# Issuing the gather of the next expert block first, with its list of slots read one block further ahead

## The chip, the cores and the metric

One core of a Trainium2 chip runs the whole kernel. The metric is device time in microseconds (us), and three runs of the kernel before took 1669.04 to 1670.67 us, 1669.05 in the median. The engines named here are TensorE (PE in the profile, its weight loads PEld), VectorE (DVE), ScalarE (ACT), GpSimd (POOL) and SyncE (SP, which issues most transfers).

## The reference, cut to what matters

The reference is one layer of a hybrid decoder: a normalisation, one input projection, a gated short convolution beside a Mamba-2 scan, an output projection, and then a mixture of experts. The change is in the mixture alone:

```
logits = xt @ router_w + router_b                 # 512 tokens, 32 experts
top_vals, top_idx = top_k(logits, 4); gates = softmax(top_vals)
# sort the 2048 (token, expert) pairs by expert, cut each expert's list into blocks
def run_block(tok, g, e):
    xb = xt[tok]                                   # gather of rows
    gu = xb @ w_gate_up[e] + b_gate_up[e]
    glu = minimum(gu[:, :1024], 7); lin = clip(gu[:, 1024:], -7, 7)
    act = glu * sigmoid(1.702 * glu) * (lin + 1)
    return (act @ w_down[e] + b_down[e]) * g
out = zeros.at[slot_tok].add(yb)                   # back to the tokens
```

## The kernel before, in words

The first 500 us are the projections, the scan and the router. GpSimd then scatters each pair's token number and output row into a table in DRAM, `slot_table`, with one stretch of slots for each expert. A loop over blocks follows, at most 96 slots each. Its count `n_blocks` is read at run time; in the profiled execution it is 32, one block for each of the 32 experts. Every engine runs its own loop over the blocks, and semaphores keep them in step.

In a block TensorE works through 12 pieces of weights, 1 MB each, held in 12 slots: eight for the gate and up product (L1415 to L1421) and four for the down product (L1422 to L1428). SP refills each slot as soon as TensorE has passed it, for the block after (`pieces`, L403). VectorE does two halves of SwiGLU per block (`swiglu`, L1094 to L1118), the first after piece 3 and the second after piece 7, with a sigmoid on ScalarE for each. Then it waits for the gathered rows of the next block (`x_in`) and transposes them into `xT` (`x_transposed`, L1077 to L1081). TensorE waits for that transpose (`xT_ready`) at the head of each block. ScalarE copies a block's finished output from PSUM to `y_sb` (L721) once TensorE has done piece 11 and once `y_room` says that the earlier output has left `y_sb`.

GpSimd handles the rows. `list_rows` (L503) issues four small reads of the slot list, one to each group of 32 partitions, into `idx_raw`; `lane_rows` (L509) adds a lane's offset and writes `idx_next`; `gather` (L512) issues three indirect transfers, called its parts here, from the normalised rows in DRAM into `xg`; `scatter` (L519) issues three from `y_sb` to the expert rows in DRAM, by `idx_now`. `hold` (L470) is a list of semaphore waits and one count. In the kernel before, iteration j reads the list of block j + 1, waits for it, adds, waits until block j's rows have been transposed, gathers block j + 1, waits for block j's output, scatters it, waits until the scatter has landed, and copies `idx_next` to `idx_now`. All of it is in the order of GpSimd's one instruction queue. Ahead of the loop the same steps are done once for block 0.

Of the kernel before, what the change touches and what calls it, by code (L numbers as in the profile page):

```python
# [33 lines left out]
ds = bass.ds  # L34
# [12 lines left out]
EXPERTS, TOPK = 32, 4  # L47
# [3 lines left out]
BLOCK = 96  # L51
BLOCKS_MAX = -(-SEQ // BLOCK)
CAPACITY = BLOCKS_MAX * BLOCK
# [7 lines left out]
LANES, LANE = 4, 32  # L61
GRANULES = BLOCK // LANE
# [41 lines left out]
def build(nc, xT_d, xrow_d, par_d, wdt_d, win_d, wout_d, rows_d, rw_d, rb_d, moe_d, bgu_d, bd_d, out_d):  # L104
    ctx = ExitStack()
    with ctx:
        def sem(name):
            return ctx.enter_context(nc.semaphore(name))

        def sb(name, shape, dt=F32):  # L110
            return ctx.enter_context(nc.sbuf_tensor(name, shape, dt))
# [30 lines left out]
        def view(region, at, *shape):  # L142
# [92 lines left out]
        blocks = sb("blocks", [P, 2 * LIST + 6], I32)  # L235
# [37 lines left out]
        idx_in, idx_moved, x_in, xT_ready, lane_ready = (  # L273
            sem("idx_in"), sem("idx_moved"), sem("x_in"), sem("xT_ready"), sem("lane_ready"))
# [4 lines left out]
        y_ready, y_free_moe, y_out, y_room = sem("y_ready"), sem("y_free_moe"), sem("y_out"), sem("y_room")  # L279
# [156 lines left out]
        def _(pool):  # L436
# [33 lines left out]
            def hold(*waits):  # L470

                for sem, value in waits:
                    pool.wait_ge(sem, value)
                pool.sem_inc(pool_passed, 1)
# [28 lines left out]
            def list_rows(base):  # L503

                for l in range(LANES):
                    pool.dma_start(idx_raw[l * LANE:(l + 1) * LANE, :],  # L506
                                   table_d[ds(base, BLOCK), :].rearrange("(r g) t -> r (g t)", g=GRANULES)).then_inc(idx_in, 16)

            def lane_rows():  # L509
                return g.tensor_tensor(idx_next[:, :], idx_raw[:, :], lane_off[:, :], ALU.add)  # L510

            def gather():  # L512
                for n in range(GRANULES):
                    g.indirect_dma_start(out=xg[:, n, :], out_offset=None, in_=n2_parts,  # L514
                                         in_offset=bass.IndirectOffsetOnAxis(
                                             ap=idx_next[:, 2 * n:2 * n + 1].bitcast(U32), axis=0),
                                         bounds_check=SEQ * LANES - 1, oob_is_err=False).then_inc(x_in, 16)

            def scatter():  # L519
                for n in range(GRANULES):  # L520
                    g.indirect_dma_start(out=yk_parts, in_=y_sb[:, n, :], in_offset=None,  # L521
                                         out_offset=bass.IndirectOffsetOnAxis(
                                             ap=idx_now[:, 2 * n + 1:2 * n + 2].bitcast(U32), axis=0),
                                         bounds_check=TOPK * SEQ * LANES - 1, oob_is_err=False).then_inc(y_out, 16)
# [6 lines left out]
            gather()  # L531
            pool.wait_ge(list_in, 16)
            n_blocks = pool.value_load(blocks[0:1, 2 * LIST + 4:2 * LIST + 5], min_val=EXPERTS, max_val=LIST - 1)
            pool.wait_ge(x_in, 16 * GRANULES)
            g.tensor_copy(idx_now[:, :], idx_next[:, :]).then_inc(idx_moved, 1)
            pool.wait_ge(idx_moved, 2)
            pool.sem_inc(y_room, 1)
            with pool.Fori(0, n_blocks) as j:

                base = pool.value_load(blocks[0:1, ds(2 * j + 2, 1)], min_val=0, max_val=EXPERTS * CAPACITY - BLOCK)  # L540
                list_rows(base)
                hold((idx_in, j * (16 * LANES) + 32 * LANES))
                lane_rows().then_inc(idx_moved, 1)
                hold((idx_moved, j * 2 + 3), (xT_ready, j + 1))
                gather()

                hold((y_ready, j + 1))
                scatter()
                hold((y_out, j * (16 * GRANULES) + 16 * GRANULES), (x_in, j * (16 * GRANULES) + 32 * GRANULES))
                pool.sem_inc(y_room, 1)  # L550
                g.tensor_copy(idx_now[:, :], idx_next[:, :]).then_inc(idx_moved, 1)
                hold((idx_moved, j * 2 + 4))

        @block.scalar
        def _(act):
# [950 lines left out]
```

## Time and profile before

| what | value |
|---|---|
| median of three runs | 1669.05 us (1669.04 to 1670.67) |
| the profiled execution's own time | 1669.67 us |
| its span, from first to last instruction | 1668.1 us |
| mean granted TensorE clock, share of full | 0.968 |
| busy: TensorE, weight loads, VectorE, ScalarE, GpSimd | 93%, 73%, 38%, 17%, 19% |
| DMA moved | 478.80 MB, 287 GB/s in the mean |
| transfers of expert weights | 384 of 1 MB, 6.8 us from issue to landing in the median |

A share is an engine's busy time over the span. It doesn't say whether other work hides it: the waits and the order in time do. In the rows below, times are from the start of the span.

### The profile page before, as it was taken

The numbers are of one execution on the slowest core, as the hardware profiler recorded it, in microseconds if no ns is written. First come the engines' busy times: TensorE is split into PE (matmuls) and PEld (weight loads), VectorE is DVE, ScalarE is ACT, GpSimd is POOL, SyncE is SP. The second block draws the span as 40 slices with busy tenths as digits, with TensorE's granted clock in tenths as the row PEclk, the third lists the DMA queues.
The fourth block names the chain that finished last, engine by engine and source line by source line (L and its number), as shares of the span: only waits on it lengthen the run. The fifth ranks groups of instructions, "written<-read, shape, count | busy, mean of one in ns | idle before, by whom it ended". The sixth has DMA issues, their size and how long they took to land.

```text
span 1668.1 us, 50092 instructions
## 1 busy us (share of the span) xinstructions
PE 1553.6 (93%) x21227; PEld 1219.8 (73%) x21227; DVE 626.2 (38%) x1336; ACT 284.6 (17%) x385; POOL 312.4 (19%) x439
## 2 busy tenths in 40 slices
PE   6898999999992999999999999999999999999992
PEld 4897888874451777788787787878787787777760
DVE  5666889862123223222222222222222222222227
ACT  5543333341111000100001000100010000100011
POOL 1000000000023122222222222222222222222220
PEclk9998999999995999999999999999999999999995
DMA  3222222334252999999999999999999999999926
GB/s 113 80 77 97 102 101 101 151 126 177 95 188 59 369 396 382 383 391 389 393 384 384 383 383 389 378 393 389 393 378 387 388 392 373 405 392 386 382 100 252
DMA packets 80425, 478.80 MB, mean 287 GB/s; under 512 B 17122, under 2 KB 17706, under 8 KB 26258
## 3 DMA queue, kind: packets, MB, share of 16 engines
q1 hardware_dynamic: 66258, 461.13, 71.0%
q0 software_dynamic: 14144, 17.37, 3.0%
q8 instruction: 14, 0.23, 0.1%
q14 instruction: 9, 0.07, 0.0%
HBM read 469.95 MB, written 16.97 MB: 292 GB/s over the span
## 4 chain that ended last, share of the span: by engine, by line
PE 63%; issue 2%; DVE 2%; DMA 2%; POOL 1%; ACT 0%; POOLq 0%; ACTq 0%; SPq 0%
PE bank L1397 62%; PE bank L1437 1%; DVE reg_b L1139 1%; DVE reg_x L1139 1%; DMA moe_f<-n_scratch,idx_next 1%; DMA idx_raw<-slot_table 0%; DMA expert_rows<-moe_f,idx_now 0%; POOL idx_raw L506 0%; POOL slot_table L493 0%; POOL moe_f L514 0%; DVE reg_x L1156 0%; DVE reg_b L1156 0%; DMA reg_x<-in_b_down 0%; DVE moe_f L1080 0%; POOL expert_rows L521 0%
## 5 line engine op out<-in xcount | busy, mean ns | idle before, releaser
L1397 PE MATMUL bank<-ring,moe_f 128*32 128x256 f32 x18432 | 1063.5, 380 | 32.2 <-DVE moe_f L1080 14.1
L1397 PEld LDWEIGHTS bank<-ring,moe_f 128*32 128x32 f32 x18432 | 843.3, 110 | 252.5 <-issue 114.6
L1103 DVE STREAM_TRANSPOSE moe_f<-bank 128x384 f32<-128x384 f32 x64 | 37.3, 583 | 672.6 <-PE bank L1397 643.4
L1169 PE MATMUL bank<-n_hi,w_hi 128*128 128x264 f32 (+2 forms) x640 | 198.9, 311 | 7.0 <-DVE w_lo L763 6.3
L1169 PE MATMUL bank<-n_lo,w_hi 128*128 128x264 f32 (+2 forms) x640 | 196.2, 307 | 0.0
L1169 PE MATMUL bank<-n_hi,w_lo 128*128 128x264 f32 (+2 forms) x640 | 196.0, 306 | 0.0
L521 POOL DMA_INDIRECT expert_rows<-moe_f,idx_now x96 | 96.4, 1005 | 382.2 <-ACT moe_f L721 362.7
L718 ACT ACTIVATE moe_f<-moe_f 128x384 f32<-128x384 f32 x64 | 33.5, 523 | 689.5 <-DVE moe_f L1106 591.0
L1169 PEld LDWEIGHTS bank<-n_hi,w_hi 128*128 128x128 f32 x640 | 121.2, 189 | 15.8 <-issue 9.3
L1169 PEld LDWEIGHTS bank<-n_lo,w_hi 128*128 128x128 f32 x640 | 121.3, 190 | 5.7 <-issue 0.5
L1169 PEld LDWEIGHTS bank<-n_hi,w_lo 128*128 128x128 f32 x640 | 121.3, 189 | 5.5
L514 POOL DMA_INDIRECT moe_f<-n_scratch,idx_next x99 | 104.0, 1051 | 54.9 <-POOL idx_next L510 31.5
L1299 PE MATMUL bank<-ring,reg_vcs 128*128 128x512 f32 x256 | 111.7, 594 | 0.0
L1299 PEld LDWEIGHTS bank<-ring,reg_vcs 128*128 128x128 f32 x256 | 48.0, 190 | 57.7 <-issue 57.7
L506 POOL DMA_DIRECT2D idx_raw<-slot_table x132 | 70.1, 552 | 60.5 <-issue 60.5
L721 ACT COPY moe_f<-bank 128x768 f32<-128x768 f32 x32 | 25.6, 800 | 303.0 <-PE bank L1397 303.0
L1080 DVE STREAM_TRANSPOSE moe_f<-moe_f 128x768 f32<-128x768 f32 x33 | 32.3, 977 | 117.3 <-DMA moe_f<-n_scratch,idx_next 117.3
L763 DVE TENSOR_TENSOR w_lo<-ring,w_hi 128x1024 fp32r<-128x1024 f32 x48 | 58.4, 1219 | 14.7 <-ACT w_hi L577 14.7
L577 ACT CAST w_hi<-ring 128x1024 fp32r<-128x1024 f32 x48 | 50.5, 1054 | 50.8 <-PE bank L1169 50.7
L493 POOL DMA_INDIRECT slot_table<-val,pos_i x16 | 15.7, 979 | 226.4 <-DVE pos_i L1026 222.7
L1106 DVE TENSOR_SCALAR moe_f<-moe_f 128x96 f32<-128x96 f32 x256 | 52.7, 272 | 10.2 <-DVE moe_f L1103 5.5
L1111 DVE TENSOR_SCALAR moe_f<-moe_f 128x96 f32<-128x96 f32 x256 | 52.9, 277 | 9.4
(208 smaller groups left out, 812.5 us busy)
## 6 DMA issues: line engine op xcount, KB each, us to landing
ring<-in_moe SPq DMA_DIRECT2D x384, 1024.0 KB, 6.8
ring<-in_w_in SPq DMA_DIRECT2D x24, 1024.0 KB, 6.2
ring<-in_w_out SPq DMA_DIRECT2D x10, 1024.0 KB, 7.2
ring<-acs_scratch SPq DMA_DIRECT2D x4, 1024.0 KB, 6.8
ring<-expert_rows SPq DMA_DIRECT2D x4, 1024.0 KB, 6.4
ring<-expert_rows SPq DMA_DIRECT2D x2, 2048.0 KB, 13.9
reg_vcs<-in_xT SPq DMA_DIRECT2D x4, 528.0 KB, 7.2
idx_raw<-slot_table POOLq DMA_DIRECT2D x132, 0.8 KB, 4.8
```

Source lines behind the costliest of these rows:

```text
L506: pool.dma_start(idx_raw[l * LANE:(l + 1) * LANE, :], table_d[ds(base, BLOCK), :].rearrange("(r g) t -> r (g t)", g=GRANULES)).then_inc(id ...
L514: g.indirect_dma_start(out=xg[:, n, :], out_offset=None, in_=n2_parts, in_offset=bass.IndirectOffsetOnAxis(ap=idx_next[:, 2 * n:2 * n + 1] ...
L521: g.indirect_dma_start(out=yk_parts, in_=y_sb[:, n, :], in_offset=None, out_offset=bass.IndirectOffsetOnAxis(ap=idx_now[:, 2 * n + 1:2 * n ...
L577: a.copy(w_hi[:, n % 2, :], slot(s)[:, t * KC * P:(t + 1) * KC * P]).then_inc(wh_ready, 1)
L718: a.activation(sig, glu, ACT.Sigmoid, scale=ALPHA).then_inc(sig_ready, 1)
L763: v.tensor_tensor(w_lo[:, n % 2, :], slot(s)[:, t * KC * P:(t + 1) * KC * P], w_hi[:, n % 2, :].bitcast(F32), ALU.subtract).then_inc(wl_re ...
L1103: v.transpose(glu.rearrange("p b (g r) -> p g b r", g=GRANULES), gate).then_inc(gate_raw, 1)
L1106: ins = v.tensor_scalar(glu[:, b, :], glu[:, b, :], bias_col(0, b), LIMIT, ALU.add, ALU.min)
L1111: ins = v.tensor_scalar(up[:, b, :], up[:, b, :], bias_col(1, b), 1.0 - LIMIT, ALU.add, ALU.max)
L1169: ins = mm(out, w[:, n % 2, c * P:(c + 1) * P], x[:, c, first:first + width], start=c == 0 and m == 0, stop=c == KC - 1 and m == 2)
L1299: ins = mm(bank[:, 2 * m + hf, :], y[:, (2 * r + e) % KC, m * P:(m + 1) * P], slot(s)[:, e * D + hf * 512:e * D + (hf + 1) * 512], start=f ...
L1397: ins = mm(out[l * LANE:(l + 1) * LANE, g * QUARTER:(g + 1) * QUARTER], x[:, at, g * LANE:(g + 1) * LANE], w[:, l * QUARTER:(l + 1) * QUAR ...
```

## The change

The gather becomes the first thing in an iteration on GpSimd. For that, iteration j finds the sum `idx_next` of block j + 1 ready, and reads the list of block j + 2 behind the gather. The addition moves to the end of the iteration, behind the landing of the scatter and the copy to `idx_now`. Before the loop the list of block 1 is read and added in addition; it always begins at slot `CAPACITY`.

```
             n_blocks = pool.value_load(blocks[0:1, 2 * LIST + 4:2 * LIST + 5], min_val=EXPERTS, max_val=LIST - 1)
+            list_rows(CAPACITY)
             pool.wait_ge(x_in, 16 * GRANULES)
             g.tensor_copy(idx_now[:, :], idx_next[:, :]).then_inc(idx_moved, 1)
             pool.wait_ge(idx_moved, 2)
+            pool.wait_ge(idx_in, 32 * LANES)
+            lane_rows().then_inc(idx_moved, 1)
+            pool.wait_ge(idx_moved, 3)
             pool.sem_inc(y_room, 1)
             with pool.Fori(0, n_blocks) as j:
 
-                base = pool.value_load(blocks[0:1, ds(2 * j + 2, 1)], min_val=0, max_val=EXPERTS * CAPACITY - BLOCK)
+                hold((xT_ready, j + 1))
+                gather()
+                base = pool.value_load(blocks[0:1, ds(2 * j + 4, 1)], min_val=0, max_val=EXPERTS * CAPACITY - BLOCK)
                 list_rows(base)
-                hold((idx_in, j * (16 * LANES) + 32 * LANES))
-                lane_rows().then_inc(idx_moved, 1)
-                hold((idx_moved, j * 2 + 3), (xT_ready, j + 1))
-                gather()
 
                 hold((y_ready, j + 1))
                 scatter()
-                hold((y_out, j * (16 * GRANULES) + 16 * GRANULES), (x_in, j * (16 * GRANULES) + 32 * GRANULES))
+                hold((idx_in, j * (16 * LANES) + 48 * LANES), (x_in, j * (16 * GRANULES) + 32 * GRANULES),
+                     (y_out, j * (16 * GRANULES) + 16 * GRANULES))
                 pool.sem_inc(y_room, 1)
                 g.tensor_copy(idx_now[:, :], idx_next[:, :]).then_inc(idx_moved, 1)
                 hold((idx_moved, j * 2 + 4))
+                lane_rows().then_inc(idx_moved, 1)
+                hold((idx_moved, j * 2 + 5))
```

## Rows read from the trace of the kernel before

**Rows 1.** The page, busy time: engine, us (share of span) x instructions.

```profile
PE 1553.6 (93%) x21227; PEld 1219.8 (73%) x21227; DVE 626.2 (38%) x1336; ACT 284.6 (17%) x385; POOL 312.4 (19%) x439
```

**Rows 2.** Waits, 571 to 1586 us: engine, line <- releaser: us, times, longest.

```profile
DVE moe_f L1080 <- DMA moe_f<-n_scratch,idx_next: 105.2, 28, 6.9
...
PEld bank L1397 <- issue: 95.1, 178, 2.0
```

**Rows 3.** Waits of SP's queue, 480 to 1620 us.

```profile
SPq L327 <- PE bank L1397: 763.1, 353, 18.0
```

**Rows 4.** Timeline of one block, with the last block's copy: start, us, what [idle before].

```profile
605.66 0.80 ACT L721 COPY moe_f<-bank 128x768 f32<-128x768 f32 x1 [8.96 <-PE bank L1397]
...
616.64 0.19 POOL L551 COPY idx_now<-idx_next 128x6 int32<-128x6 int32 x1 [5.67 <-DMA expert_rows<-moe_f,idx_now]
617.08 0.58 DVE L1103 STREAM_TRANSPOSE moe_f<-bank 128x384 f32<-128x384 f32 x1 [14.31 <-PE bank L1397]
...
618.53 2.14 POOL L506 DMA_DIRECT2D idx_raw<-slot_table  x4 [1.70 <-issue]
...
625.70 0.19 POOL L510 TENSOR_TENSOR idx_next<-idx_raw,lane_off 128x6 int32<-128x6 int32 x1 [5.02 <-DMA idx_raw<-slot_table]
626.88 1.09 POOL L514 DMA_INDIRECT moe_f<-n_scratch,idx_next  x1 [0.99 <-POOL idx_next L510]
627.44 0.58 DVE L1103 STREAM_TRANSPOSE moe_f<-bank 128x384 f32<-128x384 f32 x1 [6.17 <-PE bank L1397]
...
629.62 1.00 POOL L514 DMA_INDIRECT moe_f<-n_scratch,idx_next  x1 [0.30 <-issue]
...
635.63 0.98 DVE L1080 STREAM_TRANSPOSE moe_f<-moe_f 128x768 f32<-128x768 f32 x1 [3.82 <-DMA moe_f<-n_scratch,idx_next]
639.34 0.80 ACT L721 COPY moe_f<-bank 128x768 f32<-128x768 f32 x1 [9.73 <-PE bank L1397]
...
1620.26 0.80 ACT L721 COPY moe_f<-bank 128x768 f32<-128x768 f32 x1 [8.34 <-PE bank L1397]
```

**Rows 5.** Timeline of the weight loads in the same block, behind the gather.

```profile
629.71 0.14 PEld L1397 LDWEIGHTS bank<-ring,moe_f 128*32 128x32 f32 x3 [0.59 <-issue]
630.46 0.13 PEld L1397 LDWEIGHTS bank<-ring,moe_f 128*32 128x32 f32 x2 [0.61 <-issue]
631.22 8.81 PEld L1397 LDWEIGHTS bank<-ring,moe_f 128*32 128x32 f32 x167 [0.62 <-issue]
```

**Rows 6.** Busy time by stretch: stretch us, each engine (instructions), clock, DMA share, GB/s.

```profile
618.53:624.80 6.27, 6.27 (x124) 4.92 (x117) 2.53 (x8) 0.52 (x1) 2.14 (x4) 1.00 1.00 413
...
629.71:631.90 2.19, 1.91 (x18) 0.90 (x21) 2.03 (x6) 0.00 (x0) 0.91 (x1) 1.00 0.94 361
```

**Rows 7.** Timeline around the block that starts late, GpSimd, weight loads and TensorE.

```profile
1375.46 1.04 POOL L514 DMA_INDIRECT moe_f<-n_scratch,idx_next  x1 [2.42 <-issue]
...
1378.29 4.49 PEld L1397 LDWEIGHTS bank<-ring,moe_f 128*32 128x32 f32 x85 [0.43 <-issue]
...
1384.75 3.54 PE L1397 MATMUL bank<-ring,moe_f 128*32 128x256 f32 x59 [1.49 <-DVE moe_f L1080]
```

**Rows 8.** Timeline of the next block, weight loads and VectorE.

```profile
1405.32 0.17 PEld L1397 LDWEIGHTS bank<-ring,moe_f 128*32 128x32 f32 x5 [0.24 <-issue]
1406.07 0.19 PEld L1397 LDWEIGHTS bank<-ring,moe_f 128*32 128x32 f32 x5 [0.59 <-issue]
1406.83 13.16 PEld L1397 LDWEIGHTS bank<-ring,moe_f 128*32 128x32 f32 x248 [0.57 <-issue]
...
1407.96 0.58 DVE L1103 STREAM_TRANSPOSE moe_f<-bank 128x384 f32<-128x384 f32 x1 [7.25 <-PE bank L1397]
```

**Rows 9.** DMA queues, 571 to 1586 us: queue, packets, MB, share of 16 engines.

```profile
q8 instruction: 1, 0.02, 0.0%
```

**Rows 10.** Timeline at the two ends of the expert stage.

```profile
533.11 1.00 POOL L514 DMA_INDIRECT moe_f<-n_scratch,idx_next  x1 [0.31 <-issue]
...
1622.66 12.87 PE L1437 MATMUL bank<-reg_x,reg_a 32*128 32x512 f32 x16 [2.51 <-DMA reg_x<-in_b_down]
```

## The prediction

> **What bounds the kernel now.** I read the page first, then the waits of the expert stage, then single blocks engine by engine. TensorE is busy for 93% of the span [rows 1], so a gain has to appear as less TensorE idle time or as faster issue. The expert stage is 32 blocks. The copy of a block's output by ScalarE (L721) marks each block's end: from 605.66 to 1620.26 there are 30 blocks, 33.82 us each [rows 4]. The weights are not late: the queue of SP spends 763.1 us waiting for TensorE to release a slot [rows 3], and a slot is needed again only 12 pieces later. So transfers of weights follow TensorE, and TensorE sets the end.
>
> Who keeps TensorE from issuing? Of waits that the profile can name, between 571 and 1586 us, VectorE waits 105.2 us (28 times) for the gather before its transpose L1080 [rows 2]. That looks like the gain to be had, but it isn't on the path by itself: in the block that ends at 639.34 the transpose starts at 635.63 and takes 0.98, so it is done at 636.61. TensorE wants it when the block ends, about 2.7 us later [rows 4]. VectorE's wait is hidden. Only once in the stretch is it not: ahead of the block that starts at 1384.75 TensorE waits 1.49 us for the transpose. There GpSimd had paused 2.42 us between the first and the second part of the gather, which used up the slack (both in [rows 7]).
>
> The larger loss has no named releaser: the weight loads of TensorE stand still for "issue", 95.1 us in 178 pieces [rows 2], some 3.2 us for each of the 30 blocks. In one block they are easy to place. The gather is issued at 626.88, its third part at 629.62 [rows 4], and three gaps of 0.59, 0.61 and 0.62 stand at 629.71, 630.46 and 631.22 [rows 5]: 1.82 us per gather. In 629.71 to 631.90 TensorE begins 21 weight loads in 2.19 us, 9.6 per us, but 117 in 6.27 us, 18.7 per us, in 618.53 to 624.80 [rows 6]. The scatter has three such gaps of its own, which the change leaves where they are. The gaps come 2.83 us after the first part is issued, and they depend on how many parts follow closely: after the lone first part in the late block there is none, after the two that follow its pause one of 0.43 us [rows 7], after three in a row 1.82 [rows 5]. They follow GpSimd's issuing, not TensorE's place in its program. So for this change I ask two things: does the gather get early enough to save the late block, and does the new order on GpSimd change the gaps?
>
> **The gather, moved up.** In the block shown, GpSimd's copy of the slots (L551) starts at 616.64. Then come the four reads of the list at 618.53, their landing, the add L510 at 625.70, and the first gather at 626.88 [rows 4]. After the change the add follows the copy at once. From the add's start to the first gather takes 626.88 - 625.70 = 1.18; with 0.3 for the copy and its wait and 0.3 for the turn of the loop (estimates, both parts of the 1.89 us that now lie between the start of the copy and that of the reads) the gather starts near 616.64 + 1.8 = 618.4, 8.5 us earlier. The wait for xT_ready that the gather stands behind was met by the transpose of the previous block, long before. Its three parts take 629.62 - 626.88 + 1.00 = 3.74 and land 635.63 - 630.62 = 5.0 later [rows 4], so near 627.2. VectorE is free at 635.63 - 3.82 = 631.81 [rows 4], and the transpose then runs without a wait and is done 6.2 us or more before TensorE wants it, against 2.7 now. What is late next in a block is nothing on this chain: the transpose is bound by VectorE's own SwiGLU, which needs piece 7.
>
> Gain on the path: the 1.49 us of the late block, and no more, as no other block of the stretch waits. Against it, GpSimd's pause there had split the gather, which spared gaps of 1.82 - 0.43 = 1.39 us. If the pause goes, so does this saving. The term lies between -1.5 and -0.1; I take -1.0, since a pause that stays somewhere in GpSimd's program still splits something but now delays nobody.
>
> **The list, one block further ahead.** Four reads (2.14 us at 618.53 [rows 4]) and one load of a register stay in each block, only behind the gather. They start near 622.4 to 623.7 and are over by 625.9. The scatter, next on GpSimd, needs the block's output: 639.34 + 0.80 [rows 4]. That leaves 14 us. The reads land 625.70 - 618.53 = 7.2 after their start, near 631, and are first waited for behind the landing of the scatter, near 650. The new wait for idx_in is therefore met on arrival, and what queues behind it (y_room, the copy, the add) is not held. y_room is still given before the copy and is wanted only at the next block's end. Its direct cost is 0.
>
> **The gaps in their new company.** The gather keeps its three parts, so I keep its 1.82 us. Its place changes: from beside the second SwiGLU (VectorE L1103 at 627.44, gather from 626.88) to 1.3 us behind the start of the first (617.08) [rows 4]. One block shows what the place can be worth: its gather ran ahead of its second SwiGLU (which began at 1407.96) and its gaps were 0.24 + 0.59 + 0.57 = 1.40 [rows 8]. In the new place the gather still overlaps 2.9 us of SwiGLU's 4.2. I take 0, by the row it resembles most, with -0.42 per block as the low end and, estimated as half of that distance, +0.2 as the high end. The list reads behind the gather are the term no row shows in that position. Alone they make no gap (18.7 loads per us just while they are issued and landing [rows 6]), though the full three-part gather, 3.74 us long, does. From two parts to three the gaps grew by 1.39 us for 1.35 us more of issuing. If the reads simply prolonged the gather's issuing at that strength, 2.14 us more would cost 2.2 us per block; that is the upper end, 68 us over 31 blocks. The lower end is 0. I take 0: two parts, 2.4 us, already give a gap of 0.43, whereas 2.14 us of list reads give none, so reads are weaker than gathers; and in the late block a pause of 2.4 us was enough for TensorE to start again with the full 2.83 us before its gap.
>
> The DMA queues show one instruction packet in 1015 us [rows 9], so TensorE's program isn't visibly brought in by the rings the gather uses. The Trainium skill, "DMA: Bandwidth & Descriptors", section on queues, rings and completion order, says that instruction refill has its own row of rings and that each engine takes turns among rows packet by packet. If TensorE's gaps were refills waiting behind GpSimd's packets, the list directly behind the gather would stretch them, which speaks against this change and leads to the upper end above. The rows bear it out only weakly: the reads' own packets cause no gap, and the gaps are over by 631.9, while the gather lands until 635.6.
>
> **The two ends.** Before the loop a list read and an add are new. They stand between the last part of the first gather (533.11 + 1.00 [rows 10]) and the copy; TensorE's start depends on VectorE's transpose, which waits for the gather alone. Cost 0; at most the reads' 2.1 us, if they delayed its landing. The end of the kernel keeps its order: the last scatter, then the sums. TensorE's last 16 products, 12.87 us [rows 10], may start at a slightly different granted clock; I allow 1 us either way.
>
> **The sum.** The profiled execution took 1669.67 (span 1668.1). With -1.0 it becomes 1668.7. It lies 0.6 above the median of the three runs, 1669.05, so for the median I say 1668.0.
>
> **Rivals.**
> 1. Slower, by the list behind the gather. Place: TensorE's weight loads, 3 to 5 us behind the first gather. It decides as soon as the reads hold TensorE's issue at a third or more of a gather's strength. At 0.8 us per block, a bit over a third of the upper end, 31 blocks cost 25 us: 1668 + 25 = 1693. For it: the reads now come when the gather has just used up TensorE's lead. Against it: reads alone show no gap.
> 2. Slower, mildly, by the overlap: with 0.2 us per block, 6 us, 1674. For it: VectorE is at work right from the gather's first part. Against it: much the same held before.
> 3. Faster, by a cheaper place: 31 x 0.42 = 13, so 1655. For it: the block of [rows 8]. Against it: that gather had no SwiGLU beside it, the new one has.
> 4. The change doesn't do what it says, the gather still late because it waits for the scatter's landing. It cannot be later than now, and would leave 1669: this falls into the forecast.
>
> **Chances.** Forecast with rival 4: 0.46. Rival 1: 0.20, rival 2: 0.14, rival 3: 0.20. A measurement of this kernel tells about 0.2%, 3.3 us, from no change. The forecast lies inside that with a little spill to either side: same 0.45, faster 0.22, slower 0.33. Range for 8 in 10: 1656 to 1690, which takes most of rival 3 and the near half of rival 1. The forecast's own range is 1665 to 1672.
>
> **What would show it.** Right: L514 starts 8 us earlier in a block, before L506; the wait of VectorE L1080 for the gather all but gone; TensorE waits for L1080 only at the start; the gaps for "issue" still near 3.2 us per block. Rival 1 shows as a fourth and further gap behind the third, when L506 is issued, and blocks longer than 33.82. Rival 3 shows as three gaps of 1.4 or less. A wait of TensorE for weights, or of GpSimd's scatter for its turn, would make the reasoning wrong at its root.

## The result, and the profile after

The changed kernel took 1674.88 us in the median of 17 runs (1672.03 to 1676.64), the kernel before beside it 1669.37 (1665.99 to 1673.01). The ratio is 1.0031, 95% interval 1.0023 to 1.0038: 5.5 us slower, clear of the measurement. I had forecast 1668.0 and no change that can be measured. Run again on two chips in the course of the study, the two kernels kept this ratio nearly (1.0032 and 1.0042). The experiments below ran on four chips, on which the kernel before took 1662.66 to 1670.0 us. So only ratios, or runs of one chip, are compared below. The profiled execution took 1678.44 us, 3.6 above its median.

The waits of the expert stage of the changed kernel, 571 to 1586 us (engine, line <- releaser: us, times, longest), against [rows 2]:

```profile
PEld bank L1402 <- issue: 99.8, 180, 0.6
...
PE bank L1402 <- issue: 14.5, 48, 0.4
```

VectorE's wait of 105.2 us for the gather is gone from this list, and no wait of TensorE for the transpose is left in it. What has grown is the time in which TensorE's weight loads stand still with no releaser, from 95.1 to 99.8 us. The same kind of wait of its matmuls, which was 5.7 us before, is 14.5.

The timeline of one block, against [rows 4]:

```profile
607.27 0.80 ACT L726 COPY moe_f<-bank 128x768 f32<-128x768 f32 x1 [8.34 <-PE bank L1402]
...
618.22 0.19 POOL L554 COPY idx_now<-idx_next 128x6 int32<-128x6 int32 x1 [5.57 <-DMA expert_rows<-moe_f,idx_now]
618.60 0.19 POOL L510 TENSOR_TENSOR idx_next<-idx_raw,lane_off 128x6 int32<-128x6 int32 x1 [0.19 <-POOL idx_now L554]
619.12 0.58 DVE L1108 STREAM_TRANSPOSE moe_f<-bank 128x384 f32<-128x384 f32 x1 [17.23 <-PE bank L1402]
620.09 1.08 POOL L514 DMA_INDIRECT moe_f<-n_scratch,idx_next  x1 [1.30 <-issue]
621.48 1.02 POOL L514 DMA_INDIRECT moe_f<-n_scratch,idx_next  x1 [0.31 <-issue]
622.81 1.00 POOL L514 DMA_INDIRECT moe_f<-n_scratch,idx_next  x1 [0.30 <-issue]
623.81 2.08 POOL L506 DMA_DIRECT2D idx_raw<-slot_table  x4
...
635.27 0.97 DVE L1085 STREAM_TRANSPOSE moe_f<-moe_f 128x768 f32<-128x768 f32 x1
641.62 0.80 ACT L726 COPY moe_f<-bank 128x768 f32<-128x768 f32 x1 [8.34 <-PE bank L1402]
...
1629.39 0.80 ACT L726 COPY moe_f<-bank 128x768 f32<-128x768 f32 x1 [8.34 <-PE bank L1402]
```

Two things are to be seen. The transpose L1085 has no wait in front of it any more and ends at 636.24, 5.4 us before the block does. And the four list reads follow the third part of the gather with no idle time at all: 622.81 + 1.00 is 623.81. From 607.27 to 1629.39 there are 30 blocks, 34.07 us each, against 33.82.

The weight loads of the same block behind the gather, against [rows 5], and the stretch of these gaps (stretch us; PE, PEld, DVE, ACT, POOL busy with instructions; clock, DMA share, GB/s):

```profile
622.94 0.11 PEld L1402 LDWEIGHTS bank<-ring,moe_f 128*32 128x32 f32 x1 [0.64 <-issue]
623.69 0.17 PEld L1402 LDWEIGHTS bank<-ring,moe_f 128*32 128x32 f32 x6 [0.64 <-issue]
624.45 21.31 PEld L1402 LDWEIGHTS bank<-ring,moe_f 128*32 128x32 f32 x395 [0.59 <-issue]
...
622.30:624.45 2.15, 1.38 (x13) 0.28 (x9) 1.06 (x2) 0.00 (x0) 1.84 (x4) 1.00 0.84 349
```

The same stretch of gaps in the kernel before, and the wait of its matmuls, 571 to 1586 us:

```profile
629.12:631.22 2.10, 1.72 (x15) 0.27 (x6) 1.92 (x6) 0.48 (x1) 1.19 (x2) 1.00 0.96 361
...
PE bank L1397 <- issue: 5.7, 25, 0.3
```

The gaps are still three, no fourth has come, and they are hardly longer: 1.87 us together against 1.82. A row's bracket is the idle time ahead of its start, so the stretch from the beginning of the first gap to the end of the third is 622.30 to 624.45 here and 629.12 to 631.22 before. (The stretch in [rows 6] begins 0.59 us later and ends 0.68 us later, so its 21 weight loads can't be set against the 9 here.) In it TensorE starts 13 matmuls in 2.15 us, where it was 15 in 2.10. The gaps of the weight loads show little of the rise. I therefore count, in every run, the matmuls that TensorE starts from 2 to 6 us behind the first part of each gather or scatter, and compare with one for each 54 ns, its quiet rate in all of the runs. What is missing is called the loss below. In the mean of 28 blocks the loss behind the gather rose from 1.48 to 1.73 us, 0.25 per block, and behind the scatter it stayed at 1.20. The blocks grew by the same 0.25 us. Some 0.04 of it is a single gather: the late block's, which GpSimd's pause had split before, lost 0.22 us there. (The 0.25 us over 31 blocks make 7.8 us. The medians differ by 5.5, the two profiled executions by 8.8.)

### The profile page after: what moved, and what is told of

Its sections match the earlier page's. It is cut to its first block, busy times and chain, and to the rows that moved or that the text cites. A ratio compares the mean times of both kernels' runs of the same rounds, so it can differ in the third digit from the quotient of the medians.

```text
span 1676.8 us, 50066 instructions
## 1 busy us (share of the span) xinstructions
PE 1557.8 (93%) x21227; PEld 1235.7 (74%) x21227; DVE 624.5 (37%) x1336; ACT 284.6 (17%) x385; POOL 316.8 (19%) x444
## 4 chain that ended last, share of the span: by engine, by line
PE 64%; issue 2%; DVE 2%; DMA 0%; POOL 0%; ACT 0%; POOLq 0%; SPq 0%
PE bank L1402 64%; PE bank L1442 1%; DVE reg_b L1144 1%; DVE reg_x L1144 1%; POOL slot_table L493 0%; DMA moe_f<-n_scratch,idx_next 0%; DVE reg_x L1161 0%; DVE reg_b L1161 0%; DMA reg_x<-in_b_down 0%; DMA idx_raw<-slot_table 0%; POOL idx_raw L506 0%; DVE reg_a L1133 0%; ACT reg_a L733 0%; DVE moe_f L1085 0%; POOLq L533 0%
## 5 line engine op out<-in xcount | busy, mean ns | idle before, releaser
L1402 PE MATMUL bank<-ring,moe_f 128*32 128x256 f32 x18432 | 1065.1, 380 | 37.7 <-issue 14.5
L1402 PEld LDWEIGHTS bank<-ring,moe_f 128*32 128x32 f32 x18432 | 856.8, 110 | 246.0 <-issue 118.4
```

The costliest lines, as they stand in the source:

```text
L1402: ins = mm(out[l * LANE:(l + 1) * LANE, g * QUARTER:(g + 1) * QUARTER], x[:, at, g * LANE:(g + 1) * LANE], w[:, l * QUARTER:(l + 1) * QUAR ...
```

## The experiments

**One condition at a time, five runs on two chips.** The first edit puts the list reads apart from the gather:

```
+                hold((piece_used, j * PIECES + 8))
                 base = pool.value_load(blocks[0:1, ds(2 * j + 4, 1)], ...)
                 list_rows(base)
```

> The changed kernel, but the list reads wait for TensorE's piece 8, some 6 us behind the gather. In the changed kernel TensorE issues about 1.84 us too little behind each gather (by counting its matmuls against one per 53.4 ns), before 1.60. Theory A (the loss grew because the gather now runs right beside VectorE's first SwiGLU): nothing changes, 1.8 to 1.9 us per gather, blocks of 34.09 us, 1674 to 1676. Theory B (the loss grew because the list reads are issued directly behind the gather): the loss falls back to 1.6 and 31 blocks give back 7 us, 1667 to 1668.

Measured: 1662.33 against 1662.66 for before, ratio 0.9994 (0.9984 to 1.0004), loss 1.42. Theory A had said no change, which is 1.003 of before. The second edit keeps VectorE's SwiGLU away from the gather:

```
-                hold((xT_ready, j + 1))
+                hold((xT_ready, j + 1), (act_ready, j * 2 + 1))
                 gather()
```

> The changed kernel, but the gather also waits for the end of VectorE's first SwiGLU (act_ready), so that it is issued 16.5 to 20.2 us into the block, between the two SwiGLU halves; the list reads stay directly behind it. Theory A: with VectorE idle beside the gather the loss falls to the 1.05 to 1.25 us of gathers and scatters that had no SwiGLU beside them, 0.6 us per block, 31 x 0.6 = 19 us: 1655 to 1660. Theory B: the reads are still behind it, loss 1.84, no change, 1674 to 1676. In both the rows land about 25 us into the block, before VectorE is free at 27, so the transpose does not wait.

Measured: 1656.01, ratio 0.9956 (0.9942 to 0.9969), loss 1.18. Theory B had said no change. Neither theory alone stands. But this chip also lost less behind its untouched scatter, 1.09 to 1.11 us, so the changed kernel, the kernel before and both edits together were run on another.

> The changed kernel unchanged, so that it stands on the same chip as the others of this study, which ran on a chip where the kernel before takes 1662.7 instead of 1669.4. The run with the list reads 6 us behind the gather came out at 0.9994 of before, where theory A (only the SwiGLU beside the gather counts) had said 1.003. If theory B is right as well, this one is 1.002 to 1.004 of before and its gather costs TensorE 0.2 us more per block than the 1.41 of that run. If that run was only a faster chip, this one is 0.999 to 1.000 too and costs 1.4.

> The kernel before, for its trace on this chip and for the floor of the comparison. Ratio 1.000 within 0.001. Its gather's loss on the first chip was 1.60 us per block by counted matmuls; if the chip itself is what differs, both gather and scatter lose some 0.1 us less here.

> The changed kernel with both edits: the gather waits for the end of the first SwiGLU, and the list reads for TensorE's piece 8, now about 2 us behind the gather's last part instead of directly behind. Theory A alone: same as with the gather's wait alone, 0.9956 of before, loss 1.27 per block. Theory B as well: a further 0.15 to 0.3 us per block, 5 to 9 us, 0.990 to 0.993.

Measured there, each against before's 1668.23: the changed kernel 1674.3, ratio 1.0032 (1.0020 to 1.0045), loss 1.70; before again 1.0011 (1.0001 to 1.0021), loss 1.46; both edits 1658.45, 0.9938 (0.9925 to 0.9952), loss 1.11. The kernel before against itself comes out 0.1% off: that is the floor of these ratios.

**The square of four on one chip.**

> The changed kernel, first corner of a square of four on one chip: gather beside the first SwiGLU, list reads directly behind it. 1.003 of before; gather's loss 1.40 to 1.43 times the scatter's of the same run.

> Second corner: list reads 6 us behind. If the reads directly behind account for most of the rise (theory B), 0.999 to 1.001 of before, 4 to 6 us under the first corner. If they account for none (A alone, and the earlier difference was the chip's), 1.003.

> Third corner: gather held for the end of the first SwiGLU, reads directly behind. 0.9945 to 0.997 of before, 10 to 14 us under the first corner, by both theories' present sizes (0.4 us per block for a SwiGLU beside the gather).

> Fourth corner: both. If the two costs simply add, the reads give back the same 4 to 6 us here as between the first two corners: 0.991 to 0.994 of before. If the reads matter only while VectorE is busy as well, it equals the third corner.

| | reads directly behind the gather | reads apart |
|---|---|---|
| gather beside the first SwiGLU | 1676.6, ratio 1.0042, loss 1.71 | 1669.06, ratio 0.9990, loss 1.53 |
| gather behind the first SwiGLU | 1663.94, ratio 0.9963, loss 1.27 | 1658.81, ratio 0.9931, loss 1.11 |

The kernel before took 1670.0 on it, and the scatter's loss was 1.20 to 1.22 in all four. The waits of the weight loads, 571 to 1586 us, in the four kernels. The changed one:

```profile
PEld bank L1402 <- issue: 98.3, 178, 0.6
```

Reads apart:

```profile
PEld bank L1403 <- issue: 96.1, 177, 0.6
```

Gather behind the SwiGLU:

```profile
PEld bank L1402 <- issue: 92.1, 179, 0.6
```

Both:

```profile
PEld bank L1403 <- issue: 87.2, 175, 0.6
```

The two costs add, within the noise. Reads directly behind the gather cost 0.16 to 0.18 us of loss per block, 7.5 and 5.1 us of time. A SwiGLU beside the gather costs 0.42 to 0.44 us per block, 12.7 and 10.3 us. The order with its reads apart is at 0.9990 (0.9980 to 0.9999), the kernel before within the floor. So the list reads' new place accounts for the measured slowdown, and the gather's own move is worth nothing by itself.

The traces of the square also tell when this cost arises. Counted from 1 to 3.6 us behind the gather's first part, TensorE loses 1.26 us with the reads directly behind and 1.08 with them apart, and in the lower row 0.86 and 0.68: that is the whole difference. From 3.6 to 6 us all four lose the same, 0.46 to 0.49. But the first read starts on GpSimd's track 3.70 us behind the first part at the earliest. So the cost is complete before a read is issued there. What differs up to then is GpSimd's register work for the reads, which its sequencer does ahead of its engine: the register load L546 starts 0.93 us behind the gather's first part and takes 0.29, and the register moves of the first reads follow, beside the gather's second and third part. With the reads apart, all of that stands behind the wait. Whether the load or the moves cost was not tried. In one block of the first corner, the register load (its length in ns, and its start) and GpSimd's timeline:

```profile
L546 POOLq TENSOR_LOAD <-blocks x1: 295/295/295, 720.6 to 720.6; - x1
...
719.63 1.08 POOL L514 DMA_INDIRECT moe_f<-n_scratch,idx_next  x1 [1.29 <-issue]
721.01 1.02 POOL L514 DMA_INDIRECT moe_f<-n_scratch,idx_next  x1 [0.31 <-issue]
722.34 1.22 POOL L514 DMA_INDIRECT moe_f<-n_scratch,idx_next  x1 [0.30 <-issue]
723.56 2.08 POOL L506 DMA_DIRECT2D idx_raw<-slot_table  x4
```

**Do more reads cost more?** The reads once more, into a tile that nobody uses:

```
                 list_rows(base)
+                list_rows(base, idx_two)
```

> The changed kernel with the four list reads issued twice, the second time into an unused tile, all directly behind the gather: 4.1 us of reads instead of 2.1. Theory B (reads directly behind a gather prolong its hold on TensorE's issue; moving them away gave back 0.15 to 0.2 us per block) in its strong form, every further read costs the same: 0.15 to 0.2 us more per block, 5 to 6 us, 1.006 to 1.008 of before. In its weak form, only the first of them counts, because TensorE's lead is rebuilt while further reads are issued: no change, 1.002 to 1.004.

Measured: 1668.9 against 1662.71, ratio 1.0034 (1.0021 to 1.0047), loss 1.60 beside a scatter's 1.15. The strong form, 1.006 to 1.008, is out: four further reads cost nothing to be measured. (The changed kernel itself was not run on this chip.) The reason that the weak form gave, a lead rebuilt while further reads are issued, isn't needed: the cost is there before the first read, as the square shows.

```profile
622.44 1.00 POOL L515 DMA_INDIRECT moe_f<-n_scratch,idx_next  x1 [0.30 <-issue]
623.44 2.08 POOL L507 DMA_DIRECT2D idx_raw<-slot_table  x4
625.49 1.98 POOL L507 DMA_DIRECT2D idx_two<-slot_table  x4
...
623.99 6.03 PEld L1404 LDWEIGHTS bank<-ring,moe_f 128*32 128x32 f32 x116 [0.56 <-issue]
```

These are GpSimd's timeline and that of the weight loads. The loads run without a gap from 623.99 on, while six of the eight reads are still to be issued.

**What of the SwiGLU costs?** VectorE's elements stay, six of its instructions per half go, and with them the right biases of three groups in four:

```
-                    for b in range(FF_BLOCKS):
-                        ins = v.tensor_scalar(glu[:, b, :], glu[:, b, :], bias_col(0, b), LIMIT, ALU.add, ALU.min)
+                    ins = v.tensor_scalar(glu, glu, bias_col(0, 0), LIMIT, ALU.add, ALU.min)
```

and the same for `up`.

> The changed kernel, but each group of four bias-and-clip instructions of VectorE (128x96 each) is one of 128x384 with one bias column, so the right biases of the other three groups are left out. VectorE moves the same elements in 6 instructions fewer per SwiGLU half. If what SwiGLU beside the gather costs comes from VectorE's count of instructions, the gather's loss falls from 1.8 to about 1.5 and the time by 8 to 10 us against the changed kernel; if from its data traffic, or from the waits alone, nothing changes beyond 2 us. The shorter SwiGLU itself is off TensorE's path.

Measured: 1664.38 against 1674.3 for the changed kernel on that chip, ratio to before 0.9975 (0.9964 to 0.9985), 9.9 us less; loss 1.36 instead of 1.70. That is most of the 0.42 us that a SwiGLU beside the gather costs. The same elements pass VectorE, so this part of the cost isn't set by the amount of data. Three things went down together, and the run doesn't separate them: VectorE's instructions, the register work that stands with each of them, and VectorE's busy time in the 4.5 us behind the gather's first part, from 3.47 to 2.17 us in the mean. That the count of instructions is what holds TensorE back is therefore argued, not shown. The Trainium skill, "GPSIMD Engine Reference", section "Key points", says that GpSimd shares its SBUF interfaces with VectorE and contends with its two-port and two-input forms. No run here tests that: the two-input instructions of the SwiGLU were left as they are, and 9.9 us went all the same.

**Is it the closeness of the parts?** The gather's parts wait for one piece of TensorE each:

```
             def gather(paces=None):
                 for n in range(GRANULES):
+                    if paces is not None:
+                        hold((piece_used, paces(n)))
...
+                gather(lambda n: j * PIECES + (5 + n))
```

> The changed kernel, but each of the three parts of the gather waits for one more piece of TensorE (pieces 5, 6 and 7), so they are issued about 2.8 us apart instead of 1.36. Theory C (TensorE runs on a lead of issued work that GpSimd's issuing eats up and that a pause of 2 us restores; a lone part costs nothing, two close ones 0.4 us, three 1.6 to 1.8): the loss behind the gather is 0 to 0.2 us per block, 31 x 1.7 = 53 us less: 1620 to 1626. Its rival (each part costs about a third of the loss wherever it stands): 1672 to 1676. The last part lands about 26 us into the block, so that VectorE waits 0 to 1 us, which is hidden.

Measured: 1618.49, ratio 0.9728 (0.9713 to 0.9743). The loss behind the gather is 0.06, behind the scatter still 1.12. Waits of the weight loads, 571 to 1586 us, and GpSimd's timeline:

```profile
PEld bank L1404 <- issue: 42.8, 91, 0.6
...
618.69 1.11 POOL L516 DMA_INDIRECT moe_f<-n_scratch,idx_next  x1 [3.61 <-PE bank L1404]
621.29 1.02 POOL L516 DMA_INDIRECT moe_f<-n_scratch,idx_next  x1 [1.48 <-PE bank L1404]
623.83 1.00 POOL L516 DMA_INDIRECT moe_f<-n_scratch,idx_next  x1 [1.52 <-PE bank L1404]
624.93 2.13 POOL L506 DMA_DIRECT2D idx_raw<-slot_table  x4
```

The same transfers, 2.6 us apart instead of 1.35, cost TensorE next to nothing, and half of the gaps are gone (91, where the changed kernel had 180). The list reads stand directly behind the last part here too, and beside a lone part they cost nothing either.

**Both spaced.** Also two fills (`g.memset` of an unused 128x736 region, with a wait for each) ahead of the scatter's second and third part, pieces 6 to 8 for the gather, 9 for the reads.

> As the one before with pieces 6, 7 and 8 for the gather and piece 9 for the list reads, and the three parts of the scatter 1.6 us apart as well, by two fills of an unused tile of 128x736 on GpSimd ahead of the second and third part. Theory C: both losses go or nearly so, the scatter's 1.3 us per block to 0 to 0.3: 31 x (1.84 + 1.32 - 0.3) = 89 us less than the changed kernel, less about 1 us for a later last scatter: 1585 to 1600. If a pause of 1.6 us is too short for the lead to come back, the scatter keeps 0.5 to 1.0 us: 1605 to 1620. The rival of C (a fixed cost per part): 1674 and up.

> The kernel with both paced again, on this chip, to stand beside the one with one fill: 0.955 to 0.957 of before, losses behind gather and scatter 0.0 to 0.1 us per block, blocks of 31.2 us.

> As the kernel with both paced, but one fill instead of two ahead of the scatter's second and third part, so that some 0.8 us less lies between them (parts about 2.6 us apart instead of 3.5). It asks how long a pause the lead of TensorE needs. If it is restored within 1.5 us, as the rows of before let me think, no loss comes back: 0.0 to 0.1 us per block behind the scatter, time equal to both paced within 2 us or 1 us less. If it needs the full 2 to 2.5 us, 0.3 to 0.6 us per block come back, 10 to 19 us more.

Measured: 1589.89, ratio 0.9558 (0.9543 to 0.9573), and again on another chip 1590.38, 0.9563 (0.9548 to 0.9579). With one fill instead of two 1589.68, 0.9554 (0.9539 to 0.9570), losses -0.03 behind the scatter and 0.11 behind the gather: parts 2.6 us apart are enough. This beats the kernel before by 73 us, and the changed one by more. Waits of the weight loads from 571 us on, and timelines of weight loads, GpSimd and VectorE, of the first:

```profile
PEld bank L1410 <- issue: 4.7, 9, 0.6
PEld bank L1410 <- DMA ring<-in_moe: 3.7, 12, 0.4
...
600.06 40.05 PEld L1410 LDWEIGHTS bank<-ring,moe_f 128*32 128x32 f32 x744
...
603.59 1.05 POOL L528 DMA_INDIRECT expert_rows<-moe_f,idx_now  x1 [6.09 <-ACT moe_f L734]
...
607.13 1.03 POOL L528 DMA_INDIRECT expert_rows<-moe_f,idx_now  x1 [0.89 <-POOL reg_a L526]
...
610.60 0.98 POOL L528 DMA_INDIRECT expert_rows<-moe_f,idx_now  x1 [0.86 <-POOL reg_a L526]
...
629.40 0.98 DVE L1093 STREAM_TRANSPOSE moe_f<-moe_f 128x768 f32<-128x768 f32 x1 [2.64 <-DMA moe_f<-n_scratch,idx_next]
```

744 weight loads in one stretch, across a whole block and its scatter and gather. A block takes 31.2 us. For the first time TensorE also waits for weights (3.7 us, the second row), and the transfers now run at 415 GB/s in the mean, 387 before. They may be the next bound; no run tests it.

**Is the new order needed for that?** The old order, scatter spaced by two fills, gather held for pieces 9 to 11.

> The kernel before, in its own order (list reads, then the gather), with the scatter's parts spaced by two fills each and the gather's parts held for pieces 9, 10 and 11. It asks whether the new order is of use once the parts are spaced. The scatter lands 15.6 us into the block, the reads start at 17.7 and land at 24.9, the gather runs from 26.1 to 30 and lands near 35, so the transpose ends near 36 where TensorE could start at 31.2: if the chain of waits counts as told, TensorE waits 4 to 5 us for it in every block, and the time is 1700 to 1750, against 1590 to 1596 for the new order spaced. If the rows land sooner when TensorE and its weights stand still, 1650 to 1700. If the order did not matter, it would be near 1596.

Measured: 1817.08, ratio 1.0926 (1.089 to 1.0963), beyond my range. TensorE's timeline, and a stretch behind its stall with the granted clock in the third column from the end:

```profile
617.16 33.62 PE L1404 MATMUL bank<-ring,moe_f 128*32 128x256 f32 x576 [4.54 <-DVE moe_f L1087]
656.13 4.21 PE L1404 MATMUL bank<-ring,moe_f 128*32 128x256 f32 x44 [5.35 <-DVE moe_f L1087]
...
616.50:621.50 5.00, 4.34 (x44) 2.06 (x48) 0.43 (x1) 0.00 (x0) 3.11 (x5) 0.50 0.30 120
```

TensorE waits for the transpose in every block, 4.4 to 6.8 us, 5.4 in the mean, where I had computed 4 to 5. What I had not is that the clock is granted at half, 1.2 GHz, behind each of these stalls, for 2.6 to 6.0 us of TensorE's work, 4.3 in the mean. That adds some 2.1 us per block: 31.2, 5.4 and 2.1 make 38.7, and a block takes 38.8. The reordering is of no use alone, but it makes the room for spacing the parts. The old order was run with this one spacing only; its scatter spaced alone was not tried.

## Why the prediction was wrong

**The move of the gather** held to 0.1 us in the block shown. I had its first part 12.7 us behind the end of the previous block (618.4 - 605.66); it is 12.8 (620.09 - 607.27). The transpose no longer waits. I said it would be done 6.2 us before TensorE wants it; it is 5.4.

**The stall of the late block** is gone, as told. GpSimd's pause is still in the program, and now falls between the parts of a scatter, where it spares gaps and holds nobody. GpSimd and the weight loads behind it:

```profile
1363.15 1.03 POOL L521 DMA_INDIRECT expert_rows<-moe_f,idx_now  x1 [2.47 <-issue]
...
1365.99 2.11 PEld L1402 LDWEIGHTS bank<-ring,moe_f 128*32 128x32 f32 x42 [0.49 <-issue]
```

**The list reads** had direct cost 0, which holds: no engine waits for them.

**The gaps in their new company** is the step that failed. I took 0 for the reads behind the gather, on two arguments: that reads alone make no gap, and that a pause of 2.4 us restores TensorE's lead. Both observations are right, and neither fits the case. They are about the issuing of the reads, and the cost is complete before the first read is issued. What had no price in the sum, and is all that the traces show to differ by then, is GpSimd's register work for the reads, which now runs beside the gather's parts. There is no pause either: the register load, for which I had left up to 1.3 us, took no time on GpSimd's track. Having the list directly behind the gather cost 0.16 to 0.18 us per block, 5 to 7.5 us in all. Rival 1 therefore named the right cause, but its mechanism and its size were wrong: it priced 0.8 us per block by letting every read count, and it looked for a fourth gap, 3 to 5 us behind the first part, where no loss was added.

One reading of mine was off as well, without moving the sum. The 2.83 us, from the first part at 626.88 to 629.71, lead to the end of the first gap. It begins 0.59 us earlier, 2.24 us behind the first part, and the late block's 2.40 us behind the second. So TensorE's lead is some 2.2 to 2.4 us.

**The overlap with the SwiGLU**, rival 2, is the bigger cost, 0.42 to 0.44 us per block, but the kernel before paid most of it too, with the gather beside the second half. The kernel with reads apart, at 0.9990 of before, has this and the stall's gain together and comes out even. The cheaper place of rival 3 exists as well, 3 to 4 us further back in the block, as the third corner shows, but the change does not put the gather there. The gather of [rows 8], counted in the same way, lost 1.03 us, the third corner 1.27, the fourth 1.11.

**The rule on the rings.** The Trainium skill, "DMA: Bandwidth & Descriptors", section on queues, rings and completion order, puts refills in a row of rings of the runtime's own and lets each engine take turns among the rows by packet; I drew from it that refills wait behind GpSimd's packets. The spaced parts bring the same packets over the same rings in the same blocks, and the loss is gone; the doubled reads bring more of them and cost nothing. So the loss does not follow the number of packets. It follows how closely the parts of GpSimd's transfers stand; spacing their issues spaces their packets too, and no run tells the two apart.

What stays open is what TensorE's lead consists of. That it is a stock of fetched instructions, which are supplied slowly while GpSimd issues indirect transfers, fits the lead of 2.2 us, its recovery, the cost of GpSimd's register work and that of VectorE's instructions. It is argued; no record in the traces shows a fetch.

## What to carry to other kernels

When a saturated TensorE loses time to "issue" with no releaser, lay GpSimd's issues beside its gaps: three indirect transfers in a row cost 1.1 to 1.7 us each time, the same three 2.6 us apart some 0.1 or less, and a wait for TensorE's own progress between them is enough to space them. Removing a wait that work already hides gains nothing, while the place it frees may be what pays; and a small cost looked at alone says little on what it costs beside something that has used up the slack. An engine's queue also does register work ahead, so what is written behind a transfer can cost beside it.

## What the runs showed of the hardware

The loss behind close indirect transfers doesn't grow evenly with their number: next to none for one, 0.4 us for two (in a single block, [rows 7]), 1.1 to 1.2 for three with VectorE idle. The first gap begins 2.2 us behind the first part, and 4.5 us behind it the loss is over. VectorE's work at the same time adds to it: six instructions fewer per SwiGLU half, with the same elements, took off 0.34 us. List reads written directly behind the transfers add 0.16 to 0.18, all of it before the first read is issued. Chips differ in it: the scatter's loss was 1.10 and 1.15 us on the two where the kernel before took 1662.7 us, and 1.20 to 1.23 on those where it took 1668 to 1670. A stall of TensorE of 4.5 us, ahead of 617.16, was followed by half the clock (granted clock 0.50, 1.2 GHz) until 621.9; the one of 1.49 us in [rows 7] was not.
